# A streaming encoder layer on eight cores: the running streams' attention three head pairs abreast, and the output projection moved into the attention stage

## The chip, the cores and the metric

The kernel runs on one Trainium2 chip, as the same program on all eight cores with different data. A time is the device time of one execution in microseconds (us), that of the slowest core. Each core has five engines that run side by side: TensorE (PE, its weight loads PEld), VectorE (DVE), ScalarE (ACT), GpSimd (POOL) and SyncE (SP), which here only issues DMAs. They wait for one another by semaphores, and each of them works strictly in its own order.

## The reference, cut to what matters

One layer of a hybrid encoder, for a prompt of 2048 frames and for 8 running streams of 16 new frames each, in float32:

```python
h = modulate(rms_norm(x), sh1, sc1)
proj = h @ w_in                       # pooling input u, then q, k, v of 12 heads of 64, forget logits
pool_y, pool_state = pool_mixer(u, pool_hist, pos0, w_pool, pool_scale)
# streams: 1024 cached keys and values and the 16 new ones
att = fox_block(q, k_all, v_all, F_all[:, P:], F_all, P + jnp.arange(T), jnp.arange(P + T))
mix = jnp.concatenate([pool_y, att.reshape(B, T, ATT_WIDTH)], axis=-1)
x = x + g1[:, None, :] * (mix @ w_out)
h2 = modulate(rms_norm(x), sh2, sc2)
ff = jnp.square(jax.nn.relu(h2 @ w_up)) @ w_down
x = x + g2[:, None, :] * ff
```

`fox_block` is softmax attention with the bias fq[t] - fk[s], a running sum of log forget gates. The prompt's attention is causal; the layer returns x, k, v, log f and the pooling history of both.

## The kernel before, in words

Each core owns two of the prompt's sixteen 128-row tiles (256 rows) and one running stream (16 rows), together 272 rows (`ROWS`). Three stages run one behind the other, `mixing`, `out_projection` and `channel_mixing`; between two of them `run` (from L1994 on) frees the semaphores and all engines meet at a barrier. Products in float32 are made of three products of rounded halves (high by high, high by low, low by high), so most weights and activations are split into a `_hi` tile by ACT and a `_lo` tile by DVE.

`mixing` is a loop over 58 steps, written out for every engine in one order by hand. In steps 0 to 50 (`NT` is 51) PE projects one tile of keys and values per step (`project`, 24 products of 512 columns, L1647), in two halves; behind the first half stands one unit of the prompt's attention in three pieces of three successive units: `score` (L1664), `turn` (transposes, L1679), `values` (L1694); then the modulation rows' thin products (`chunk_products`, L105), the second half, and the transposes of the last tile's keys (L1739). DVE takes a tile out of PSUM, norms its keys, finds the lowest logit of the unit, splits; ACT takes the exponentials and the high halves. In steps 51 to 57 the last units run without projections, and the last quarter's pieces are merged by DVE (`merge`, L1490 to L1520, once for each of three groups of heads, at steps 49, 53 and 57).

The running stream's attention is spread over the steps from 32 on as trips of one head pair (`TRIPS`, `stream_pe`), one trip at the end of a step, all through PSUM bank `ps_x`: "now" turns the new queries and keys; then for each of six pairs "first" and "second" (logits against 512 cached keys each, L1194 and L1196) and "third": the new keys' logits (L1199), the values' product of the pair two back (L1204, cached values stationary, 32 columns streaming) and the turning of the probabilities of the pair before (L1210, products with a small diagonal of inverse sums). Before a trip PE waits for DVE to have taken the one before. The last two thirds stand at steps 52 and 53. SP loads keys, values and rows of bias for one pair at a time, each behind a wait for a trip, in the same queue as all other loads; keys have one buffer. SP's loads of a unit's queries and bias rows (`t_qT`, `t_brow`, two buffers) and of weight pieces (`t_raw`, a ring of six) are issued up to two steps ahead.

The weights of the output projection are loaded and split at steps 51 to 56 (three 256 KB pieces a step). At steps 53 and 54 and behind the loop PE turns a merged group of heads (`mix_turn`, L1173), and ACT and DVE split it into `m_hi`, `m_lo`. `out_projection` then makes 192 products (L1846), one tile of 128 output columns after the other; DVE adds the gated product to x (L136, L137) and scales (L1817), ACT squares, PE sums the squares over partitions with eight products by a tile of ones (L1852), then root (L1802), reciprocal (L1823), and the normed input of the channel stage is split (L1789 on POOL, L1833, L1806, L1830). Meanwhile the first two blocks of `w_up` are split. `channel_mixing` makes 768 products up (L1963) and 768 down (L1976).

## Time and profile before

| | us |
| --- | --- |
| three runs | 956.02, 957.98, 1036.01 |
| median | 957.98 |
| profiled execution, device time | 961.32 |
| its span on the slowest core (core 7) | 959.5 |
| spans of the eight cores | 938.1 to 959.5 |

The span is the time from the first to the last instruction of one core; 1.8 us of the device time lie around it. PE is busy for 87% of the span, DVE 57%, ACT 43%, POOL 8%. Rows of the timeline give the start, the duration, the engine, the line, the operation and its tiles; "xN" behind them counts instructions merged into one row, and the bracket tells how long the engine stood idle before it, and what ended that.

### The profile page before, as it was taken

Reading aid. Unit: us, or ns where it says so; the run is one execution under the profiler, and the core shown is the slowest. Engines: PE = TensorE matmul, PEld = TensorE weight load, DVE = VectorE, ACT = ScalarE, POOL = GpSimd, SP = SyncE. Lnnn points to the kernel's source line nnn. Section 1 sums busy time; section 2 is a strip of 40 time slices with the busy share of each in tenths; the row PEclk is TensorE's granted clock in tenths of the full one; section 3 lists DMA queues with packets and bytes.
Section 4 is the critical chain, followed back from the end, with each engine's and each line's share of the span. In section 5 each row is a group of like instructions: output and inputs, shape, how many; then the busy total and the mean of one; then the engine's idle time right before and its main releaser. Section 6 shows DMA issues by size and latency. Waiting matters only on the chain. (4 is left out here: it accounts for less than half of the span.)

```text
span 959.5 us, 15649 instructions; the slowest of 8 cores (938.1 to 959.5 us)
## 1 busy us (share of the span) xinstructions
PE 835.6 (87%) x5807; PEld 701.8 (73%) x5807; DVE 548.2 (57%) x1316; ACT 415.2 (43%) x922; POOL 75.5 (8%) x108
## 2 busy tenths in 40 slices
PE   2579394999969998998999999997839599999998
PEld 0357273677858876776777868876839499999998
DVE  0421658557667757665667565575665466664443
ACT  1332624345546544555465354435332355553331
POOL 0200122112320011100021000000000100000000
PEclk9989797799989999999999898995559799999999
DMA  8774914463523456668776476745403234545553
GB/s 240 251 236 148 247 46 124 114 182 107 155 70 116 147 164 152 191 170 213 185 178 180 115 187 165 223 98 162 134 14 133 87 133 176 176 154 180 174 176 111
DMA packets 75857, 149.04 MB, mean 155 GB/s; under 512 B 9878, under 2 KB 30023, under 8 KB 73733
## 3 DMA queue, kind: packets, MB, share of 16 engines
q1 hardware_dynamic: 74373, 145.89, 53.0%
q0 software_dynamic: 1408, 2.15, 0.7%
q8 instruction: 47, 0.77, 0.3%
q14 instruction: 29, 0.24, 0.1%
HBM read 137.00 MB, written 11.00 MB: 154 GB/s over the span
## 5 line engine op out<-in xcount | busy, mean ns | idle before, releaser
L1647 PE MATMUL bank<-t_w_hi,t_x_hi 128*128 128x512 f32 x384 | 165.0, 430 | 0.0
L1647 PE MATMUL bank<-t_w_lo,t_x_hi 128*128 128x512 f32 x384 | 155.0, 404 | 0.0
L1647 PE MATMUL bank<-t_w_hi,t_x_lo 128*128 128x512 f32 x384 | 154.7, 403 | 0.0
L1647 PEld LDWEIGHTS bank<-t_w_hi,t_x_hi 128*128 128x128 f32 x384 | 75.1, 196 | 32.5 <-DVE t_kvn L1536 9.6
L1647 PEld LDWEIGHTS bank<-t_w_hi,t_x_lo 128*128 128x128 f32 x384 | 74.9, 195 | 17.6
L1647 PEld LDWEIGHTS bank<-t_w_lo,t_x_hi 128*128 128x128 f32 x384 | 75.2, 196 | 13.7 <-issue 0.5
L1963 PE MATMUL c_ps_u<-h_hi,up_hi 128*128 128x272 f32 x256 | 75.3, 294 | 11.2 <-PEq L2001 11.2
L1963 PE MATMUL c_ps_u<-h_hi,up_lo 128*128 128x272 f32 x256 | 74.9, 293 | 0.0
L1963 PE MATMUL c_ps_u<-h_lo,up_hi 128*128 128x272 f32 x256 | 74.6, 291 | 0.0
L1976 PE MATMUL c_ps_d<-c_a_hi,c_dn_hi 128*128 128x272 f32 x256 | 74.2, 290 | 0.0
L1976 PE MATMUL c_ps_d<-c_a_hi,c_dn_lo 128*128 128x272 f32 x256 | 74.1, 289 | 0.0
L1976 PE MATMUL c_ps_d<-c_a_lo,c_dn_hi 128*128 128x272 f32 x256 | 73.7, 288 | 0.0
L1434 ACT ACTIVATE t_ksplit<-t_kvn 128x256 fp32r<-128x256 f32 x48 | 20.0, 417 | 114.0 <-DVE t_kvn L1560 114.0
L1475 DVE TENSOR_TENSOR t_w_lo<-t_raw,t_w_hi 128x512 fp32r<-128x512 f32 x72 | 48.7, 693 | 36.1 <-ACT t_w_hi L1374 36.0
L1931 DVE TENSOR_TENSOR c_dn_lo<-c_dn_raw,c_dn_hi 128x1024 fp32r<-128x1024 f32 x32 | 39.2, 1225 | 43.6 <-ACT c_dn_hi L1908 43.6
L1694 PE MATMUL bank<-t_v,t_pT 128*128 128x128 f32 x408 | 60.7, 298 | 2.3 <-DVE O L1596 2.3
L1908 ACT ACTIVATE c_dn_hi<-c_dn_raw 128x1024 fp32r<-128x1024 f32 x32 | 33.8, 1058 | 55.9 <-PE c_ps_d L1976 55.9
L1451 ACT ACTIVATE t_probs<-t_probs,least 128x128 f32<-128x128 f32 (+2 forms) x84 | 46.1, 550 | 27.3 <-DVE least L1576 25.7
L1963 PEld LDWEIGHTS c_ps_u<-h_hi,up_hi 128*128 128x128 f32 x256 | 49.1, 192 | 11.6 <-issue 11.6
L1694 PEld LDWEIGHTS bank<-t_v,t_pT 128*128 128x128 f32 x408 | 55.4, 211 | 2.5 <-DVE t_pT L1581 2.4
L1536 DVE SCALAR_TENSOR_TENSOR t_kvn<-bank,rstd,t_bias 128x512 f32<-128x512 f32 x48 | 35.8, 746 | 32.8 <-PE bank L1647 28.4
L1739 PEld LDWEIGHTS bank<-ident_r,t_ksplit 128*128 128x128 f32 x192 | 21.4, 143 | 39.0 <-DVE t_ksplit L1562 33.9
(341 smaller groups left out, 1831.3 us busy)
## 6 DMA issues: line engine op xcount, KB each, us to landing
t_raw<-in_w_kv SPq DMA_DIRECT2D x72, 256.0 KB, 5.2
t_raw<-in_w_mod SPq DMA_DIRECT2D x64, 256.0 KB, 3.8
up_raw<-in_w_up SPq DMA_DIRECT2D x16, 1024.0 KB, 5.6
c_dn_raw<-in_w_down SPq DMA_DIRECT2D x32, 512.0 KB, 4.3
t_brow<-brow SPq DMA_DIRECT2D x48, 256.0 KB, 6.2
q_raw<-in_w_mod SPq DMA_DIRECT2D x16, 512.0 KB, 11.6
t_raw<-in_xt SPq DMA_DIRECT2D x32, 256.0 KB, 6.2
q_raw<-in_xt SPq DMA_DIRECT2D x14, 512.0 KB, 11.2
```

Of the source, the lines that this page charges most:

```text
L1434: act.activation(ksplit[:, :, 0, :], by_head(kvn[n % 2][:, 0:GW]), ACT.Copy).then_inc(S["k_hi_ready"], 1)
L1451: act.activation(p, p, ACT.Exp, scale=-1.0, bias=least[:, piece, HG * g + h:HG * g + h + 1], accum_out=total[:, piece, HG * g + h:HG * g + ...
L1475: dve.tensor_tensor(w_at(w_lo, item), raw_of(item)[:], w_at(w_hi, item).bitcast(F32), ALU.subtract).then_inc(S["split_ready"], 1)
L1536: dve.scalar_tensor_tensor(kvn[n % 2][:], ps_kv[(i - 1) % 2][:], keep.rstd[:, 4 * q + s:4 * q + s + 1], bias[:, g, :], ALU.mult, ALU.add). ...
L1647: last = pe.matmul(ps_kv[i % 2][0:m, :], a, c[:, at, :], start=(k == 0 and j == 0), stop=(k == KT - 1 and j == 2))
L1694: last = pe.matmul(ps_o[:, n * P:(n + 1) * P], pT[u % 2][:, part, cols], v[(HG * b + s) % V_RING][:, h, :], start=(s == first and part == ...
L1739: last = pe.transpose(ps_kt[:, h, :], ksplit[:, h].rearrange("p a d -> p (a d)"), keep.ident_r[:])
L1908: act.activation(dn_hi[s % DB][:], dn_raw[s % DB][:], ACT.Copy).then_inc(S["dn_hi_ready"], 1)
L1931: dve.tensor_tensor(dn_lo[s % DB][:], dn_raw[s % DB][:], dn_hi[s % DB][:].bitcast(F32), ALU.subtract).then_inc(S["dn_ready"], 1)
L1963: last = pe.matmul(ps_u[f % 3][:, 0:ROWS], w[s % 2][:, k, i * P:(i + 1) * P], x[:, k, :], start=(k == 0 and j == 0), stop=(k == KT - 1 and ...
L1976: last = pe.matmul(ps_d[d % 3][:, 0:ROWS], w[s % DB][:, i, :], x[:, f, :], start=(f == 0 and j == 0), stop=(f == FT - 1 and j == 2))
```

## The change

In `mixing`, the stream's attention is made for three pairs at a time (`PAIRS` = 3, two groups `NG`), each pair in its own 32 columns of PE's array (`tile_position`). The trips become "now", then "first", "second", "new" for both groups, then "early", "middle", "values", "turned" for both: 15 trips at steps 32 to 46. Probabilities are turned by transposes of 96 rows, the probabilities become the stationary operand of the values' product, and the division by the sums is made on its result. Keys are loaded as 512 columns of three pairs at a time, still into one buffer; values of three pairs have three tiles, two of them in the free end of `O`.

The output projection's weight pieces are split at steps 48, 51 and 52 to 55 (`OUT_SPLIT_AT`) into the key/value weights' tiles. The pooling part and the stream's part are split at step 51, the first two merged groups are turned at steps 51 and 55 through `ps_x`; `merge` is cut into weights and two halves of 128 columns, with the first two groups' second halves a step later. Behind the loop PE makes the 192 products in the order of `end_pe`, with eight banks at once. No product of it stands between the last units. The stage `out_projection` is gone: adding, squaring and a sum of squares on DVE (`end_dve`), the scaling by POOL (`end_pool`), and the split of the first block of `w_up` (high by ACT, low by POOL) are in `mixing`; the norm, the split of its result and that of the second block of `w_up` stand at the start of `channel_mixing`, whose first products wait for the norm's pieces one by one. Some semaphores are shared, and the scratch for POOL's DMAs is halved.

```diff
+MERGED = [BLOCKS[9 + m][1] for m in range(GROUPS)]
+OUT_ORDER = [0, 1] + [2 * g + 2 + half for g in MERGED for half in range(2)]
+OUT_SPLIT_AT = [NT - 3, NT - 2, NT, NT, NT + 1, NT + 2, NT + 3, NT + 4]
...
-        late[NT + n // 3].append(("o", n // 2, n % 2))
+        late[OUT_SPLIT_AT[n // 2]].append(("o", n // 2, n % 2))
...
-TRIPS = [("now", 0)] + [(kind, a) for a in range(PAIRS) for kind in ("first", "second", "third")] + [("third", PAIRS), ("third", PAIRS + 1)]
-TRIP_AT = {X_AT[-1] + 1 + n + (trip[1] >= PAIRS): trip for n, trip in enumerate(TRIPS)}
+NG, PAIRS, CT = 2, 3, PAST // P
+HS = HEADS // NG
+R, PW, PR = HS * NEW, 2 * HD, 2 * NEW
+TRIPS = ([("now", 0)] + [(kind, g) for g in range(NG) for kind in ("first", "second", "new")]
+         + [(kind, g) for g in range(NG) for kind in ("early", "middle", "values", "turned")])
+TRIP_AT = {X_AT[-1] + 1 + n: trip for n, trip in enumerate(TRIPS)}
...
             if kind == "now":
                 sp.wait_ge(E["tripped"], 1)
+                sp.wait_ge(x_out, 48 * len(X_ITEMS))
                 load_values(sp, 0)
                 load_rows(sp, 1)
...
+            if kind == "first":
+                sp.wait_ge(E["tripped"], TRIP_NO[kind, g] + 1)
+                load_keys(sp, g, 1)
+            if kind == "second" and g == 0:
+                sp.wait_ge(E["tripped"], TRIP_NO[kind, g] + 1)
+                load_keys(sp, 1, 0)
+            if kind == "values" and g == 0:
+                sp.wait_ge(E["tripped"], TRIP_NO[kind, g] + 1)
+                load_values(sp, 1)
...
+            if kind in ("first", "second"):
+                pe.wait_ge(E["keys_in"], 16 * (2 * g + (1 if kind == "first" else 2)))
+                for a in range(PAIRS):
+                    last = pe.matmul(ps_x[PR * a:PR * a + PR, :], query_s[:, PAIRS * g + a, :], keys_s[:, a, :], start=True, stop=True,
+                                     tile_position=(0, PR * a))
...
+            if kind == "values":
+                pe.wait_ge(E["values_in"], 32 * PAIRS * (g + 1))
+                for c in range(CT + 1):
+                    rows_of = slice(0, P if c < CT else NEW)
+                    for a in range(PAIRS):
+                        last = pe.matmul(ps_x[PR * a:PR * a + PR, 384:512], turned_p[rows_of, c, PR * a:PR * a + PR], values_s[a][rows_of, c, :],
+                                         start=(c == 0), stop=(c == CT), tile_position=(0, PR * a))
...
+        def end_pe(pe):
+            project_out(pe, range(5), range(6))
+            pe.wait_ge(E["merged"], 5)
+            turn_mixed(pe, 2, (0,), ps_o)
+            project_out(pe, (5,), range(6))
+            pe.wait_ge(E["merged"], 6)
+            pe.wait_ge(E["m_ready"], 5)
+            turn_mixed(pe, 2, (1,), ps_o)
+            project_out(pe, (6,), range(6))
+            project_out(pe, range(7), (6, 7))
+            project_out(pe, (7,), range(8))
...
+            for d in range(KT):
+                dve.wait_ge(E["projected"], d + 1)
+                add_gated(dve, x2T[:, d, :], acc[d], lambda c: keep.part(2, c), xT[:, d, :], d).then_inc(E["x2_ready"], 1)
...
+        def end_pool(pool):
+            pool.wait_ge(E["up_hi_ready"], 1)
+            pool.tensor_tensor(up_lo0[:], up_raw[0][:], up_hi0[:].bitcast(F32), ALU.subtract).then_inc(E["up_ready"], 1)
+            for d in range(KT):
+                pool.wait_ge(E["x2_ready"], d + 1)
+                for c, cols in ((0, slice(0, OWN)), (1, slice(OWN, ROWS))):
+                    scale = keep.part(4, c)[:, d:d + 1].broadcast_to([P, cols.stop - cols.start])
+                    pool.tensor_tensor(h2[:, d, cols], x2T[:, d, cols], scale, ALU.mult)
...
+        def load_up(sp):
+            sp.wait_ge(E["m_ready"], 2)
+            for s in range(2):
+                sp.dma_start(up_raw[s][:], t["w_up"][s]).then_inc(E["up_in"], 16)
...
+            pe.matmul(ps_n[:, 0:ROWS], ones[:], sum2[:], start=True, stop=True).then_inc(S["normed"], 1)
...
+                    if f == 0:
+                        pe.wait_ge(S["h_lo_ready"], 2 * (k + 1))
...
-        run(out_projection, room, x_room, wo_hi, wo_lo, m_hi, m_lo, x2T, h2_hi, h2_lo, up_raw, up_hi, up_lo)
...
+        kept = run(mixing, O)
+        run(channel_mixing, *kept)
```

How the order changes, at three places. On PE, a "third" trip of the kernel before, behind the key transposes (L1739) and ahead of the next step's projection:

```order
L1739 MATMUL bank<-ident_r,t_ksplit 128x128 x4
L1199 MATMUL bank<-s_new_kT,s_query 32x16
L1204 MATMUL bank<-s_turned_p,s_values 128x32 x9
L1210 MATMUL bank<-s_inv_diag,s_logits_139 128x32 x8
L1210 MATMUL bank<-s_inv_diag,s_logits_139 16x32
```

The "values" trip of the changed kernel at the same place of a step, step 41, its first six of 27 products (bank5 is `ps_x`, s_values0 to 2 are the three pairs):

```order
L1887 MATMUL bank2<-ident_r,t_ksplit_122 128x128 x4
L1198 MATMUL bank5<-s_values0_137,s_turned_p_143 32x128
L1198 MATMUL bank5<-s_values1_138,s_turned_p_143 32x128
L1198 MATMUL bank5<-s_values2_139,s_turned_p_143 32x128
L1198 MATMUL bank5<-s_values0_137,s_turned_p_143 32x128
L1198 MATMUL bank5<-s_values1_138,s_turned_p_143 32x128
L1198 MATMUL bank5<-s_values2_139,s_turned_p_143 32x128
```

Nine products of 32 columns for each of six pairs became 27 of 128 columns for each of two groups, and the products by the diagonal are no longer in the trip.

On SP, the loads that follow "now" before, from the unit's loads ahead of them on (L1066 and L1067 are the values of one pair):

```order
L1286 DMA t_qT_128<-qd 128x256
L1293 DMA t_brow_130<-brow 128x512
L1066 DMA s_values<-in_cv 128x8x128
L1067 DMA s_values<-vs_d 16x128
L1061 DMA s_logits_140<-nfs 16x1040 x2
L1249 DMA t_raw_104<-in_w_kv 128x512
```

And now, up to the first load of keys behind "first":

```order
L1083 DMA s_values_137<-in_cv 128x8x128
L1084 DMA s_values_137<-vs_d 16x128
L1083 DMA s_values_138<-in_cv 128x8x128
L1084 DMA s_values_138<-vs_d 16x128
L1083 DMA s_values_139<-in_cv 128x8x128
L1084 DMA s_values_139<-vs_d 16x128
L1077 DMA s_logits_142<-nfs 16x1040 x6
L1388 DMA t_raw_104<-in_w_kv 128x512
L1388 DMA t_raw_105<-in_w_kv 128x512
L1388 DMA t_raw_106<-in_w_mod 128x512
L1388 DMA t_raw_107<-in_w_mod 128x512
L1427 DMA t_qT_129<-qd 128x256
```

Three pairs' values and six heads' rows now stand in one piece ahead of a step's weight pieces, queries and bias rows; the keys' load for "second" (L1073) follows two rows behind.

On PE, the end of `mixing` before: the last unit, the last turned group, the stage's end (the two branches) and the first products of the projection:

```order
L1694 MATMUL bank7<-t_v7_117,t_pT1_135 128x128 x2
L1173 MATMUL bank2<-ident,O 128x128 x4
L282 UNCONDITIONAL_BRANCH
L1839 UNCONDITIONAL_BRANCH
L1846 MATMUL o_ps_o0<-m_hi_153,wo_hi_151 128x272
L1846 MATMUL o_ps_o0<-m_lo_154,wo_hi_151 128x272
```

The same place now, from the last unit on:

```order
L1840 MATMUL bank7<-t_v7_117,t_pT1_135 128x128 x2
L1267 MATMUL bank0<-m_hi_157,t_w_hi_98 128x272
L1267 MATMUL bank0<-m_lo_158,t_w_hi_98 128x272
L1267 MATMUL bank0<-m_hi_157,t_w_lo_99 128x272
L1267 MATMUL bank1<-m_hi_157,t_w_hi_98 128x272
```

Ninety products of six chunks and five banks stand there ahead of the first half of the last group's transposes (L1240):

```order
L1267 MATMUL bank3<-m_hi_157,t_w_hi_98 128x272
L1267 MATMUL bank3<-m_lo_158,t_w_hi_98 128x272
L1267 MATMUL bank3<-m_hi_157,t_w_lo_99 128x272
L1240 MATMUL bank7<-ident,O 128x128 x2
L1267 MATMUL bank6<-m_hi_157,t_w_hi_98 128x272
```

The projection moved ahead of the last group's transposes and of the barrier; a half of that group is turned between two banks' products.

## Rows read from the trace of the kernel before

**Rows 1.** By stretch: us, busy us of PE, PEld, DVE, ACT, POOL, then PEclk, DMA share, GB/s.
```profile
452.10:652.60 200.50, 197.85 (x1289) 155.90 (x1288) 127.22 (x393) 94.12 (x254) 9.54 (x13) 0.95 0.64 166
652.60:705.00 52.40, 40.18 (x195) 37.50 (x193) 34.45 (x105) 23.46 (x65) 0.00 (x0) 0.50 0.44 131
705.00:718.30 13.30, 1.11 (x4) 0.71 (x4) 8.78 (x23) 0.85 (x2) 0.00 (x0) 0.50 0.00 0
718.30:744.80 26.50, 26.46 (x191) 26.49 (x192) 12.24 (x31) 7.92 (x10) 0.00 (x0) 0.90 0.33 122
744.80:760.00 15.20, 3.97 (x19) 3.00 (x18) 10.94 (x25) 6.07 (x19) 3.47 (x4) 0.70 0.00 0
```

**Rows 2.** PE's groups by line in 452 to 653 us: count, busy us, mean ns, idle.
```profile
L1210 PE MATMUL bank<-s_inv_diag,s_logits 32*128 32x32 f32 (+1 forms) x90 | 12.9, 294 | 0.0
L1204 PE MATMUL bank<-s_turned_p,s_values 128*128 128x32 f32 (+1 forms) x72 | 9.2, 278 | 0.0
L1194 PE MATMUL bank<-s_keys,s_query 128*32 128x512 f32 x12 | 6.3, 605 | 0.0
L1196 PE MATMUL bank<-s_keys,s_query 128*32 128x512 f32 x12 | 6.3, 604 | 0.0
```

**Rows 3.** PE's timeline in one third trip and the next step's projection.
```profile
539.89 2.31 PE L1204 MATMUL bank<-s_turned_p,s_values 128*128 128x32 f32 x18
542.04 3.26 PE L1210 MATMUL bank<-s_inv_diag,s_logits 32*128 32x32 f32 x18
...
545.83 0.63 PE L1647 MATMUL bank<-t_w_lo,t_x_hi 128*128 128x512 f32 x1
...
549.82 0.40 PE L1647 MATMUL bank<-t_w_hi,t_x_lo 128*128 128x512 f32 x1
```

**Rows 4.** PE's timeline: one step's thin products, in four column groups.
```profile
642.87 0.62 PE L105 MATMUL bank<-t_raw,cT 128*2 128x128 f32 x16
```

**Rows 5.** DMA issues: KB each, median us to landing.
```profile
s_keys<-in_ckT SPq DMA_DIRECT2D x6, 512.0 KB, 8.1
s_values<-in_cv SPq DMA_DIRECT2D x6, 512.0 KB, 7.0
s_logits<-nfs SPq DMA_DIRECT2D x12, 65.0 KB, 5.9
```

**Rows 6.** PE's waits in 652.6 to 765 us: us in total, times, longest.
```profile
PE bank L1664 <- DMA t_qT<-qd: 5.2, 1, 5.2
PE bank L1204 <- DVE modT L122: 2.7, 1, 2.7
```

**Rows 7.** DVE's timeline: the last merge, its first full-width row and its last.
```profile
708.03 0.96 DVE L1510 TENSOR_TENSOR O<-O,gap 128x768 f32<-128x768 f32 x1
...
712.97 0.88 DVE L1520 TENSOR_TENSOR O<-O 128x256 f32<-128x256 f32 x2
```

**Rows 8.** PE's timeline from the last turned group to the output projection.
```profile
714.07 1.11 PE L1173 MATMUL bank<-ident,O 128*128 128x128 f32 x4 [9.10 <-DVEq L1625]
718.34 0.57 PE L1846 MATMUL o_ps_o<-m_hi,wo_hi 128*128 128x272 f32 x1 [3.16 <-PEq L2001]
...
723.64 0.29 PE L1846 MATMUL o_ps_o<-m_hi,wo_lo 128*128 128x272 f32 x1
```

**Rows 9.** Timeline of all engines through the norm.
```profile
748.80 0.49 ACT L1802 ACTIVATE room<-o_ps_n,eps 128x272 f32<-128x272 f32 x1 [2.58 <-PE o_ps_n L1852]
749.33 1.85 DVE L1823 RECIPROCAL room<-room 128x272 f32<-128x272 f32 x1 [3.03 <-ACT room L1802]
751.33 3.47 POOL L1789 TENSOR_TENSOR room<-room 128x272 f32<-128x272 f32 x4 [131.38 <-DVE room L1823]
...
752.49 2.74 DVE L1830 SCALAR_TENSOR_TENSOR h_lo<-room,modT,h_hi 128x256 fp32r<-128x256 f32 x4
...
755.50 1.16 DVE L1830 SCALAR_TENSOR_TENSOR h_lo<-room,modT,h_hi 128x256 fp32r<-128x256 f32 x4
...
759.98 1.28 ACT L1898 ACT_TABLE_LOAD   x1 [1.62 <-PEq L2001]
```

## What the change will do to the time

> **What bounds the kernel now.** I read first the busy time by stretch, then PE's groups by line and its timeline, then DVE's timeline where PE is idle, last the DMA issues. The stretches [rows 1] show three limits. From 452 to 653 us (steps 33 to 50) PE is busy 197.85 of 200.5 us: there PE's own work sets the time, and its clock is 0.95 on average. From 653 to 705 us (the last units) PE works 40 of 52 us, all of it at the lower level, 0.50, and DVE is busy 34.5. From 705 to 760 us the work hops: merge on DVE with PE idle, 26.5 us of products, then 15.2 us of norm with PE nearly idle. Behind 760 us come the channel stage's products, which the change leaves as they are. What shortens one of the first three moves the end by as much.
>
> **The stream on PE in steps 33 to 50.** It takes 12.9 us for the products by the diagonal, 9.2 for the values, twice 6.3 for the keys: 34.7 us in all [rows 2]; the few small ones ("now", the new keys) stay. That price is not all. A third trip is 18 and 18 records of 32 columns, 2.31 and 3.26 us long, and behind it a projection product lasts 0.63 us where it later lasts 0.40, until 549.8 [rows 3]. A mean of 0.95 between levels 1 and 0.5 is a tenth of 200.5 us at the lower level, 20 us, which does 10 us of work: 10 us are lost to the clock.
>
> What comes instead: four key trips. A pair's trip costs 6.3/6 = 1.05 us now; three abreast cost 1.05 if column groups overlap, three times that if they don't. That they do is read from the rows' products: 16 records of 128 columns in four column groups take 0.62 us, 0.039 us each [rows 4], while a record of 512 key columns takes 1.05/2 = 0.52, so 0.13 for 128. A values' trip has 27 products, 54 records: 2.1 us by the first price, 7.0 by the second. I take 2.6, near the row that has column groups. Eighteen transposes, by four in 1.11 us at the lower level [rows 8], so 0.14 each at the full one, take 2.5. Sum 4.2 + 5.2 + 2.5 = 12 us (up to 12.6 + 14 + 2.5 = 29). So 23 us go (6 to 23). Of the clock's 10 us I count 7 back (0 to 10): the long trips of 5.5 us become ones of 2.6. DVE's and ACT's stream work shrinks with the trips, beside PE: nothing on the path.
>
> Against these 30 us stand new waits; now PE is idle 2.65 us there. A step without a trip costs (200.5 - 34.7 - 10 - 2.7)/18 = 8.5 us. The keys for "second" are issued only when "first" is done, as there is one buffer, and needed a step later, 8.5 to 9.5 us. Now 512 KB land in 8.1 us [rows 5]; 768 KB take 8.1 plus 256 KB at 166 GB/s [rows 1], 9.7, or in proportion 12.2: a wait of 0 to 3.5 us in each of two places, I take 2 each. Behind "now" and behind the first "values" three pairs' values stand in one piece in SP's queue, 1.56 MB, the first time with 0.39 MB of rows [rows 5]: at 166 GB/s 9 to 12 us of transfer. Queued behind are that step's weight pieces and a unit's queries and bias rows, for which PE's `score` and with it the whole in-order queue wait. Their lead is about a step: I count 2 us at each place (0 to 8). Each wait can bring the lower clock: 2 us. At steps 48 to 50 DVE gets four weight pieces and the merge in two steps, and PE must wait for its keys: 3 us (0 to 6). Together 13. **First term: 30 - 13 = 17 us off, -7 to 33.**
>
> **The last units, 52.4 us.** Two thirds, at the lower clock, leave, and with them 2.7 us of wait; the 5.2 us for a unit's queries [rows 6] fall to the trips' SP waits and a crowd of weight pieces, and go too. But DVE becomes the limit. Its 34.5 us lose some 4 (the stream's copies, four of sixteen weight pieces), gain half of a merge's wide part, which runs from 708.03 to 713.9 [rows 7], so 3.5 with its fixed costs, because the first group's second half now runs over from step 50; 2 for halving the others; and keep some 10 of the 18 us in which it waits for ACT and PE, since score, exponential, transposes and split of a unit still follow one another. 34.5 - 4 + 3.5 + 2 + 10 = 46. The two loads of `w_up`, 2 MB ahead of the last unit's queries in SP's queue, are hidden by the second merge in steps 53 and 54; uncovered they cost 5. **Second term: 6 us off, 0 to 14.**
>
> **From the last merge to the channel stage, 55.0 us (705 to 760).** The 192 products start with the merge instead of 13.3 us behind its start [rows 1]. They took 26.5 us, the first 5 at the lower clock [rows 8]: again so, plus transposes, 28; the merge, which ends 8.9 us behind the last units [rows 7], lies beside the first 90. But the seven first tiles now end within 2.7 us of one another, and DVE has for each an addition in two pieces, 0.6 by half of L1830's 1.16 [rows 9], and a sum of squares, some 0.5: with eight tiles it ends 4 us behind PE, at 32. POOL's scaling (0.87 us a tile) stands beside it, and beside POOL the DVE row of four pieces takes 2.74 instead of 1.16 [rows 9]: 3 us more, 35. Now the barrier, some 2 (3.16 us of PE idle with a split in it [rows 8]); the table load of 1.28, hidden now behind the projection, and exposed; root and reciprocal 2.4 [rows 9] with a us of gaps: 42. The norm's split ran from 751.2 to 760: 8 more, 50, but the first 24 channel products run along with it instead of taking 5.4 us at the lower clock behind it: worth a start at 45. Block two of `w_up` is split behind the norm, 4 us, while PE has 24 more products: hidden. **Third term: 10 us off, 4 to 14.**
>
> The Trainium skill, "SBUF — State Buffer", section "Summary: rules for kernel authors", says that where DVE reads two SBUF inputs while GpSimd reads SBUF, the second to issue blocks until the first is done. Rows 9 bear it out in kind: 2.74 against 1.16 us. Taken fully, each POOL product stands in DVE's chain, eight times 0.87 = 7 us instead of my 3, and the sum below would end 4 us later, at 929.
>
> **The sum.** 17 + 6 + 10 = 33 us. The profiled execution took 961.3: 928.3. The runs' median is 958.0, 3.3 lower: **925 us**. A measurement of this kernel tells about 2% from no change, 19 us: below 939 is faster, above 977 slower.
>
> **The rivals.**
> - Transfers take the stream's gain. If the queue behind the keys and values makes PE wait at six places by 3 us instead of four by 2, with the lower clock after each, some 2 us, 30 us of waits replace my 13, and the first term falls to 0: 942. For it: one key buffer and a queue in order [rows 5]; against: a DMA share of 0.64 [rows 1].
> - The change doesn't do what it says: three pairs are not abreast. Keys cost 12.6, values 14: the first term loses 17 us, 942. Against it [rows 4]; but that row has two stationary columns, here there are 32.
> - All covers hold: no new waits, the clock stays up: 961.3 becomes 908 with the first term at 30, the second at 10, the third at 10; on the median 905.
> - Slower: the units' queries and rows, behind the stream's bulk in SP's queue, come late at each step of 33 to 46. Each late step costs a wait of some 4 us and 2 us of lower clock behind it (24 products' first half at 0.63 for 0.40 [rows 3]). All fourteen cost 84 us; 13 are counted: 925 + 71 = 996. It decides from nine such steps on, where 54 us eat the 46 that the three terms give without waits. For it: a ring of six and two buffers already run less than a step ahead, and 5.2 us were once lost so [rows 6]; against: 2.65 us idle in 200 [rows 1].
>
> **How the numbers follow.** The forecast has 0.57, the first rival 0.15, the second 0.1, the third 0.13, the last 0.05. The forecast's own range from its terms is 908 to 940. The whole range runs from a little under the third rival to a little over the first two: 900 to 950; about 2 in 10 lie outside. Faster by over 2%: nearly all of the forecast (0.52), all of the third rival, a third of the first two (0.08), together 0.75; slower 0.05; within 2% 0.2.
>
> **What would show it.** Right: keys' trips near 1.1 us for three pairs, values' near 2.6, clock near 0.98 in steps 33 to 46; PE's first output product at the start of the last merge; one table load behind the single barrier; last unit to channel products some 10 us shorter. Wrong: "second" trips or `score` waiting for DMA by several us, long chains of 0.63 us products, a values' trip of 6 us, DVE's additions stretched to over 2 us a tile beside POOL, or a longer stretch of last units with DVE idle.

## The result, and the profile after

| | before | after |
| --- | --- | --- |
| executions | 20 | 20 |
| median, us | 961.99 | 950.65 |
| lowest and highest, us | 956.02 to 1039.89 | 941.71 to 962.26 |
| ratio, 95% interval | | 0.9881 (0.9861 to 0.9902) |
| profiled execution, device time, us | 961.32 | 950.5 |
| its span on the slowest core, us | 959.5 (core 7) | 948.7 (core 3) |
| spans of the eight cores, us | 938.1 to 959.5 | 928.8 to 948.7 |

The change gives 11.3 us (1.2% of 962) where 33 were forecast: a gain that is clear of the noise, but under 2%. 950.65 lies just outside the stated range of 900 to 950. In some executions the cores of one die run at a lower clock and take longer; the ratios leave these out, and where an experiment has too few others, its stages are read from the trace.

The slowest cores of the two profiles are different cores, and the time until step 33, which the change leaves alone, differs by up to 16 us among the cores. So stages are compared as means over the eight cores. The table is worked out from each core's records on PE: the first projection product of step 33, the last product before step 51, the last unit's values, the first and the last output product, the first channel product.

| stage, mean of eight cores, us | before | forecast | after |
| --- | --- | --- | --- |
| opening to step 32 | 442.2 | 442.2 | 441.6 |
| steps 33 to 50 (first term) | 198.8 | 181.8 | 204.2 |
| of it PE idle | 2.9 | | 30.7 |
| of it granted clock, mean | 0.95 | 0.98 | 0.91 |
| last units (second term) | 53.3 | 47.3 | 51.5 |
| last unit to channel stage (third term) | 54.9 | 44.9 | 38.9 |
| channel stage | 199.3 | 199.3 | 200.3 |
| span | 948.5 | 915.5 | 936.5 |

On the slowest core of after, by stretch (us, then busy us and instructions of PE, PEld, DVE, ACT, POOL, then PEclk, DMA share, GB/s); the first four stretches answer to [rows 1]:

```profile
439.00:654.70 215.70, 176.83 (x1243) 140.10 (x1241) 117.48 (x353) 90.13 (x242) 10.42 (x9) 0.89 0.64 159
654.70:708.90 54.20, 28.42 (x140) 25.94 (x140) 37.36 (x115) 22.86 (x70) 0.00 (x0) 0.54 0.60 154
708.90:735.60 26.70, 26.70 (x197) 26.50 (x196) 15.72 (x52) 5.21 (x10) 9.01 (x11) 0.92 0.03 13
735.60:748.20 12.60, 1.29 (x3) 0.50 (x2) 7.80 (x15) 5.27 (x13) 5.92 (x11) 0.70 0.23 83
```

In the first stretch PE works 177 us where it worked 198, and yet the stretch is longer: 39 us are idle on this core. The third and the fourth show the output projection beside the merge and a shorter norm.

**The stream's own work on PE** is what was forecast. Groups by line of that stretch on PE (count, busy us, mean ns, then idle time ahead and its releaser), in place of [rows 2]:

```profile
L1181 PE MATMUL bank<-s_keys,s_query 128*32 128x512 f32 x24 | 6.0, 830 | 25.1 <-DMA s_keys<-in_ckT 25.1
L1198 PE MATMUL bank<-s_values,s_turned_p 128*32 128x128 f32 (+1 forms) x108 | 4.6, 275 | 0.0
L1170 PE MATMUL bank<-ident,s_logits 96*128 96x96 f32 (+1 forms) x18 | 2.2, 252 | 0.0
L1201 PE MATMUL bank<-ident,s_out 96*128 96x96 f32 x2 | 0.5, 272 | 0.0
```

**Where the gain went** stands at the end of the first row: 25.1 us of idle time ahead of the keys' products. PE's timeline at the four key trips (start, duration, the bracket is the idle time and its releaser), and a product behind one of them:

```profile
447.51 1.06 PE L1181 MATMUL bank<-s_keys,s_query 128*32 128x512 f32 x6
...
474.91 1.93 PE L1181 MATMUL bank<-s_keys,s_query 128*32 128x512 f32 x6 [17.85 <-DMA s_keys<-in_ckT]
...
477.36 0.63 PE L1793 MATMUL bank<-t_w_lo,t_x_hi 128*128 128x512 f32 x1
...
495.95 1.06 PE L1181 MATMUL bank<-s_keys,s_query 128*32 128x512 f32 x6
...
512.82 1.93 PE L1181 MATMUL bank<-s_keys,s_query 128*32 128x512 f32 x6 [7.23 <-DMA s_keys<-in_ckT]
```

Three pairs abreast cost 1.06 us, as one pair did. But both "second" trips wait, 17.85 and 7.23 us, and then run at the lower of the two clock levels (1.2 GHz: 1.93 for 1.06), with the projection's first products at 0.63 instead of 0.40 behind them. On the eight cores the first wait is 15.0 to 17.9 us, the second 4.1 to 7.2; together they are 21.7 us in the mean.

SP's timeline shows why the first is so long:

```profile
445.05 0.58 SPq L1084 DMA_DIRECT2D s_values<-vs_d  x1
445.67 3.27 SPq L1083 DMA_DIRECT2D s_values<-in_cv  x1
448.99 6.23 SPq L1084 DMA_DIRECT2D s_values<-vs_d  x1
...
456.91 2.72 SPq L1077 DMA_DIRECT2D s_logits<-nfs  x6
...
462.49 0.43 SPq L1073 DMA_DIRECT2D s_keys<-in_ckT  x1
...
498.74 3.31 SPq L1388 DMA_DIRECT2D t_raw<-in_w_mod  x2
...
503.05 0.44 SPq L1073 DMA_DIRECT2D s_keys<-in_ckT  x1
```

"First" ends at 448.6. The keys for "second" are issued at 462.5, 14 us later: until 459.6 SP is still issuing what stands behind "now", three pairs' values and six heads' rows, and two of these issues take 3.27 and 6.23 us instead of some 0.5; then come four weight pieces and a unit's loads. From issue to the products it is 12.4 us. For the second group nothing of that bulk is ahead, the issue comes 6 us behind the trip (first ends at 497.0, issue at 503.05), and the wait is 7.2. There SP stands at two weight pieces until DVE's splits free places in the ring of six (at 498.7 and 501.7); the merged row at 498.74 is these two. In both cases SP had not waited for the trip; it came late to the load.

**The last units.** PE waits 18.0 us a core ahead of the units' scores, where it was 6.0 before; 15.0 of them (5.7 before) end with the landing of a unit's queries (`t_qT`). Four of these waits on core 3, and below them SP:

```profile
658.83 0.48 PE L1810 MATMUL bank<-t_kT,t_qT 128*128 128x128 f32 x1 [4.15 <-DMA t_qT<-qd]
...
674.91 0.47 PE L1810 MATMUL bank<-t_kT,t_qT 128*128 128x128 f32 x1 [8.58 <-DMA t_qT<-qd]
...
687.24 0.48 PE L1810 MATMUL bank<-t_kT,t_qT 128*128 128x128 f32 x1 [3.27 <-DMA t_qT<-qd]
...
695.45 0.47 PE L1810 MATMUL bank<-t_kT,t_qT 128*128 128x128 f32 x1 [4.20 <-DMA t_qT<-qd]
```

```profile
642.94 9.08 SPq L1388 DMA_DIRECT2D t_raw<-in_w_out  x4
652.06 0.43 SPq L1427 DMA_DIRECT2D t_qT<-qd  x1
...
663.44 0.81 SPq L1388 DMA_DIRECT2D t_raw<-in_w_out  x2
664.29 0.43 SPq L1427 DMA_DIRECT2D t_qT<-qd  x1
```

The queries of the first two waits are issued directly behind output-weight pieces, and these come when the ring of six has a free place. The merged row at 642.94 is four pieces over 9 us; the queries behind them arrive in time for 658.83 only. SP's waits from 600 to 700 us (total, times, longest):

```profile
SPq L1388 <- PE bank L105: 44.1, 6, 10.4
```

So the queue waits for PE to use up the modulation pieces, and PE waits for queries that stand behind that wait. The other two waits have other loads ahead of them: the queries for 687.24 are issued at 676.48, when PE has freed their buffer, and land 10.7 us later; those for 695.45 are issued at 685.05, behind the two loads of `w_up`, and land 10.4 us later.

**The end.** DVE's timeline at the last output tiles, POOL's scaling beside it:

```profile
734.72 0.47 DVE L136 SCALAR_TENSOR_TENSOR x2T<-bank,modT,xT 128x256 f32<-128x256 f32 x1
735.12 0.22 DVE L137 SCALAR_TENSOR_TENSOR x2T<-bank,modT,xT 128x16 f32<-128x16 f32 x1
735.26 0.49 DVE L1324 TENSOR_TENSOR sum<-sum,sq 128x272 f32<-128x272 f32 x1
...
737.15 0.48 DVE L1324 TENSOR_TENSOR sum<-sum,sq 128x272 f32<-128x272 f32 x1
737.74 0.84 DVE L1327 TENSOR_TENSOR sum<-sum,sq 128x272 f32<-128x272 f32 x1
```

```profile
731.19 7.45 POOL L1336 TENSOR_TENSOR h<-x2T,modT 128x256 f32<-128x256 f32 x16 [1.71 <-DVE x2T L137]
```

The additions keep 0.47 and 0.22 us beside POOL, the sums take 0.48 or 0.49; only the last sum is stretched, to 0.84. Then the norm, one row of each step, in place of [rows 9]:

```profile
741.25 1.28 ACT L1950 ACT_TABLE_LOAD   x1 [3.56 <-PEq L2085]
...
741.57 1.27 PE L2035 MATMUL c_ps_n<-sum,c_ones 128*128 128x272 f32 x2 [5.95 <-DVE c_ones L1986]
742.88 0.49 ACT L1952 ACTIVATE c_rms<-c_ps_n,eps 128x272 f32<-128x272 f32 x1 [0.34 <-PE c_ps_n L2035]
743.39 1.85 DVE L1988 RECIPROCAL c_rms<-c_rms 128x272 f32<-128x272 f32 x1 [1.89 <-ACT c_rms L1952]
...
748.24 0.60 PE L2046 MATMUL c_ps_u<-c_h_hi,up_hi 128*128 128x272 f32 x1 [5.40 <-DVE c_h_lo L1994]
```

The last unit ends at 709.1, the channel stage starts at 748.24: 39.2 us where 45 were forecast.

### The profile page after: what moved, and what is told of

It reads as the page before. It is cut to its first block and busy times, and to the rows that moved or that the text cites. A ratio compares the mean times of both kernels' runs of the same rounds, so it can differ in the third digit from the quotient of the medians.

```text
span 948.7 us, 15399 instructions; the slowest of 8 cores (928.8 to 948.7 us)
## 1 busy us (share of the span) xinstructions
PE 800.3 (84%) x5705; PEld 672.5 (71%) x5705; DVE 540.2 (57%) x1292; ACT 410.4 (43%) x914; POOL 88.0 (9%) x120
## 5 line engine op out<-in xcount | busy, mean ns | idle before, releaser
L1793 PEld LDWEIGHTS bank<-t_w_hi,t_x_hi 128*128 128x128 f32 x384 | 75.3, 196 | 27.3 <-issue 10.1
L2009 DVE TENSOR_TENSOR c_dn_lo<-c_dn_raw,c_dn_hi 128x1024 fp32r<-128x1024 f32 x32 | 39.2, 1225 | 43.7 <-ACT c_dn_hi L1968 43.7
L1593 ACT ACTIVATE t_probs<-t_probs,least 128x128 f32<-128x128 f32 (+2 forms) x84 | 46.2, 551 | 41.0 <-DVE least L1721 39.5
L1721 DVE CUSTOM_DVE_ANT_0 t_probs<-bank,t_brow 128x128 f32<-128x128 f32 (+2 forms) x84 | 37.4, 477 | 39.7 <-DMA t_brow<-brow 22.6
L1810 PE MATMUL bank<-t_kT,t_qT 128*128 128x128 f32 (+2 forms) x84 | 29.8, 362 | 35.5 <-DMA t_qT<-qd 35.5
L1447 POOL TENSOR_TENSOR t_raw<-t_raw,modT 128x512 f32<-128x512 f32 x32 | 34.4, 1096 | 193.0 <-DMA t_raw<-in_xt 192.9
L1553 ACT ACTIVATE t_kT<-bank 128x512 fp32r<-128x512 f32 x48 | 28.4, 592 | 47.2 <-PE bank L1887 47.0
L2059 PEld LDWEIGHTS c_ps_d<-c_a_hi,c_dn_hi 128*128 128x128 f32 x256 | 48.3, 189 | 0.0
```

Source lines behind the costliest of these rows:

```text
L1447: pool.tensor_tensor(x, x, wide[:, 4 * item[2]:4 * item[2] + 4, :], ALU.mult).then_inc(S["scaled"], 1)
L1593: act.activation(p, p, ACT.Exp, scale=-1.0, bias=least[:, piece, HG * g + h:HG * g + h + 1], accum_out=total[:, piece, HG * g + h:HG * g + ...
L1721: dve.tensor_tensor_reduce(out=out, in0=src, in1=brow[u % UR][:, keys], scale=-1.0, scalar=3e38, op0=ALU.add, op1=ALU.min, accum_out=least ...
L1793: last = pe.matmul(ps_kv[i % 2][0:m, :], a, c[:, at, :], start=(k == 0 and j == 0), stop=(k == KT - 1 and j == 2))
L1810: pe.matmul(o, qT[u % UR][:, idx, 0, :], kT[b % 2][:, h, keys], start=True, stop=False)
L2009: dve.tensor_tensor(dn_lo[s % DB][:], dn_raw[s % DB][:], dn_hi[s % DB][:].bitcast(F32), ALU.subtract).then_inc(S["dn_ready"], 1)
```

## The experiments

Ten kernels, in three groups; each group shared its runs of the kernel before. The stage means are worked out as above, and "after" stands for the changed kernel. e8 changes the end alone and is not in the table.

| mean of eight cores, us | steps 33 to 50 | of it idle | clock | last units | span |
| --- | --- | --- | --- | --- | --- |
| before | 198.8 | 2.9 | 0.95 | 53.3 | 948.5 |
| after | 204.2 | 30.7 | 0.91 | 51.5 | 936.5 |
| e1, bulk late | 195.0 | 20.9 | 0.93 | 50.0 | 925.9 |
| e2, two key buffers | 183.0 | 11.8 | 0.96 | 50.7 | 914.0 |
| e3, units first | 197.6 | 26.3 | 0.92 | 46.9 | 927.9 |
| e4, up weights late | 203.2 | 28.8 | 0.91 | 49.3 | 937.2 |
| e5, e2 and units first | 176.7 | 8.4 | 0.98 | 46.9 | 904.8 |
| e6, e5 with the stream's loads last | 181.2 | 12.0 | 0.96 | 46.9 | 910.6 |
| e7, e6 with shorter splits | 177.8 | 10.1 | 0.97 | 46.4 | 905.3 |
| e9, e5 with narrow merges | 176.3 | 8.4 | 0.98 | 41.1 | 897.9 |
| e10, e5 with values one pair a step | 172.7 | 6.3 | 0.99 | 46.9 | 900.4 |

**The bulk behind "now" moved away.**

```diff
             if kind == "now":
...
-                load_values(sp, 0)
-                load_rows(sp, 1)
             if kind == "first":
...
                 load_keys(sp, g, 1)
+                if g == 0:
+                    load_rows(sp, 1)
-            if kind == "second" and g == 0:
+            if kind == "second":
                 sp.wait_ge(E["tripped"], TRIP_NO[kind, g] + 1)
-                load_keys(sp, 1, 0)
+                if g == 0:
+                    load_keys(sp, 1, 0)
+                else:
+                    load_values(sp, 0)
```

> The changed kernel, with one edit of the order of SP's loads: the values of the first three pairs and the second group's rows of bias are no longer issued behind 'now' (step 32) but behind the key trips: the rows behind the second keys' load, the values behind the second group's 'second' (step 37, four steps before they are used). Theory A (the queue): in the changed kernel's trace the keys of the first 'second' trip were issued 15 us behind the end of 'first', since SP was still issuing 1.56 MB of values and 0.39 MB of rows, and PE waited 15.0 to 17.9 us for them, against 4 to 7 us for the second group's, which have no such bulk ahead. Then the first wait falls to the size of the second, 4 to 7 us, both together to 8 to 14 us instead of 19 to 25, and the time to about 938 us. Theory B (one buffer): the load can't start before 'first' is done and 768 KB take longer than a step, whatever stands ahead: both waits stay within 3 us of what they were, and the time at 948 to 952 us.

Measured: the ratio to before is 0.9756 (0.9654 to 0.9858), the profiled execution 937.4 us. PE's key waits are 12.8 us a core instead of 21.7: the first falls to 6.8 to 8.9 us, the second stays at 4.4 to 6.0. PE's waits on core 3 in steps 33 to 50 (total, times, longest):

```profile
PE bank L1184 <- DMA s_keys<-in_ckT: 12.4, 2, 6.8
PE bank L1813 <- DMA t_qT<-qd: 7.3, 1, 7.3
```

Theory A holds for what the bulk adds, 8.9 us of 21.7. (In e3, e4 and e8, which leave the key trips alone, the key waits are 20.0, 20.0 and 19.4 us, so this share is good to about 2 us.) The rest isn't the bulk: on core 3 SP still issues the keys 7 us behind "first" (462.06 against 455.1), and they land 8.4 us later.

**Two key buffers.**

```diff
+        keys_b = Shelf(nc, "s_", nc.sbuf_base - 12 * KIB, 6 * KIB).put("keys_b", [P, PAIRS, W])
...
             if kind == "now":
...
-                load_values(sp, 0)
+                load_keys(sp, 0, 1)
                 load_rows(sp, 1)
-            if kind == "first":
+            if kind == "first" and g == 0:
                 sp.wait_ge(E["tripped"], TRIP_NO[kind, g] + 1)
-                load_keys(sp, g, 1)
-            if kind == "second" and g == 0:
+                load_keys(sp, 1, 0)
+            if kind == "second":
                 sp.wait_ge(E["tripped"], TRIP_NO[kind, g] + 1)
-                load_keys(sp, 1, 0)
+                if g == 0:
+                    load_keys(sp, 1, 1)
+                else:
+                    load_values(sp, 0)
...
```

> The changed kernel with a second buffer for keys (in the place of two of the values' tiles, which are loaded behind the second group's 'second' instead of behind 'now'): the second half of a group's keys is loaded a trip earlier and no longer waits for 'first'. If the new key waits are what the first term of the prediction missed, they go to under 2 us in all, PE's idle time in steps 33 to 50 falls from 26 to 39 us a core to 5 to 16 us (what is left are the units' queries), the clock of that stretch rises from 0.91 to about 0.95, and the time falls by 21 us of waits and some 3 us of clock, to 925 to 930 us. By theory A alone (the bulk ahead in the queue) the run with the bulk moved would already have that, within 4 us; by theory B (one buffer) all of it is here and none there. By a rival (the DMA engines are full, and what isn't waited for at the keys is waited for at the queries or values) the key waits go, t_qT's or the values' rise by as much, and the time stays over 942 us.

Measured: the profiled execution took 927.6 us; too few executions for an interval, though every one of its four, 927.6 to 945.7, lies below the lowest of before in that group, 954.7. Key waits are 0.5 us a core, idle time in steps 33 to 50 is 11.8 us, the stretch is 21.2 us shorter. The four key trips all take 1.06 us; the third row here is what is left of 25.1 us on core 3:

```profile
PE bank L1816 <- DMA t_qT<-qd: 10.6, 5, 5.5
PE bank L1893 <- DVE t_ksplit L1713: 1.4, 1, 1.4
PE bank L1187 <- DMA s_keys_b<-in_ckT: 0.9, 1, 0.9
```

So neither theory was the whole: moving the bulk gives 9 us of the stretch, the second buffer 12 more. The rival of full DMA engines falls, since the queries' waits rose by only 1.5 us there (8.2 to 9.7).

**The units' queries ahead of the weight pieces**, from step 47 on.

```diff
-                if 0 <= i + 2 < STEPS:
-                    for item in EARLY[i + 2] + MODS[i + 2] + LATE[i + 2]:
+                first = i + 2 >= 47
+                if not first:
+                    for item in (EARLY[i + 2] + MODS[i + 2] + LATE[i + 2]) if 0 <= i + 2 < STEPS else ():
                         load(item)
-                late_stores(sp, i)
+                    late_stores(sp, i)
                 if i + 2 in UNIT_AT:
...
                     sp.dma_start(brow[u % UR][:], row.broadcast_to([P, W])).then_inc(row_in[u % UR], 16)
+                if first:
+                    for item in (EARLY[i + 2] + MODS[i + 2] + LATE[i + 2]) if 0 <= i + 2 < STEPS else ():
+                        load(item)
+                    late_stores(sp, i)
```

> The changed kernel with SP's loads of a unit's queries and bias rows issued ahead of the same step's weight pieces, from the loads for step 47 on. Theory C (order of the queue): in the last units PE waits for t_qT 16 to 25 us in all, because SP holds the queries behind output-weight pieces that wait for a free place in the ring of six, which DVE frees only when the units go on. Then these waits fall under 8 us, the stretch from step 51 to the last unit falls from 51.5 to about 42 us (then DVE sets it, by the prediction's 46), and the time to 938 to 942 us. Rival D (transfers): the queries land 7 to 11 us behind their issue because other traffic fills the engines, wherever they stand in the queue: waits stay over 14 us and the time within 4 us. Rival E: weight pieces come later and their splits hold DVE and the end: the output products wait and the time rises.

Measured, in the profiled execution's stages: the last units take 46.9 us on all eight cores, within 0.02, where they took 47.6 to 54.4, and PE's waits ahead of the scores fall from 18.0 to 10.5 us. Theory C holds for the wait, and rivals D and E fall: the output products and the norm take what they took, 25.9 and 12.6 us. But the floor is the prediction's 46, not the 42 that I expected here, and the time is a miss: 947.4 us in the profiled execution, the least of six, where 938 to 942 were expected. The queries' name still stands at a wait of 5.9 us (core 1):

```profile
PE bank L1892 <- DVE t_ksplit L1712: 6.9, 1, 6.9
PE bank L1815 <- DMA t_qT<-qd: 5.9, 1, 5.9
PE bank L1815 <- issue: 3.8, 1, 3.8
```

but DVE's timeline there shows a second reason:

```profile
662.36 0.56 DVE L1660 TENSOR_TENSOR O<-O,gap 128x384 f32<-128x384 f32 x1
...
663.62 1.91 DVE L1666 SCALAR_TENSOR_TENSOR O<-O,picks 128x128 f32<-128x128 f32 x6
665.57 0.62 DVE L1670 TENSOR_TENSOR O<-O 128x128 f32<-128x128 f32 x2
666.59 0.29 DVE L1726 CUSTOM_DVE_ANT_0 t_probs<-bank,t_brow 128x128 f32<-128x128 f32 x1 [0.40 <-DVE O L1670]
```

The score at 667.59 needs the lowest logits of the unit before it (L1726, 666.59 to 667.45), which stood behind a merge half in DVE's queue; the queries land at 667.46, at the same moment. On cores 0, 2 and 3 the wait carries the name of these lowest logits, 5.9 us long on core 0, and the stage takes the same 46.9.

**The up weights' load at the end of the loop.** The edit moves `load_up(sp)` from step 53 behind the last unit's loads.

> The changed kernel with the 2 MB of the first two blocks of the up weights loaded behind the last unit's queries instead of at step 53 ahead of the last units' ones. The prediction took these loads as hidden by the merge and priced them at 5 us if uncovered. If they delay the last two units' queries (PE waits for t_qT 3.3 and 4.2 us there on core 3), the last units get 4 to 7 us shorter and the time falls to 944 to 947 us, as long as the first block's split is still done by the norm (POOL's split of it ends at 729.5 us, ACT's is ahead of that; the channel products start at 748 us, so some 15 us of room). If they are hidden: within 2 us. If the split becomes late: the stretch from the last output product to the channel stage rises over 12.6 us.

Measured: ratio 0.985 (0.9757 to 0.9943), no different from after. The last units are 2.1 us shorter in the mean, the norm stage keeps 12.6 us. So these 2 MB cost some 2 us, which is less than the cores differ (46.2 to 52.3); "hidden" was nearly right. What the queries cost did change: waits that end with their landing fall from 15.0 to 5.2 us, but some 5 us of waiting for DVE's lowest logits stand in their place.

**Both edits**, the units first now from step 35 on.

> The run with two key buffers, and in addition the units' queries and bias rows issued ahead of the same step's weight pieces, for the loads of steps 35 to 57. What the two edits gave apart (measured as means over the cores: steps 33 to 50 shorter by 21.2 us with two buffers, the last units by 4.5 us with the units first) adds up if they are two separate waits: the mean span falls from 936 to about 910 us, the time of the undisturbed runs to 915 to 922 us, and the last units take 46.9 us on every core. If one wait only takes the other's place (rival: the DMA engines are the limit of the stretch), the mean span stays over 917 us. The wait of 3 to 8 us for t_qT at step 44 stays here, since the values' bulk is still issued ahead of the queries.

Measured: ratio to before 0.9539 (0.9466 to 0.9613), median 917.1 us. The two gains add, and a third comes to them: the mean span is 904.8, 31.7 us under after, where 26 were expected; the last units take 46.9 us, and steps 33 to 50 are 6.3 us shorter than in e2, since the queries come first there too and no longer keep PE waiting (9.7 us a core in e2, 0.5 here). That the wait at step 44 would stay was wrong: the queries are now early, and what comes late behind the values is the weight pieces (4.7 us a core at the modulation products), as these rows of core 3 show:

```profile
PE bank L105 <- DMA t_raw<-in_w_mod: 4.4, 4, 2.3
PE bank L1898 <- DVE t_ksplit L1718: 2.3, 2, 1.4
```

**The stream's loads last in their step.**

```diff
-                stream_loads(sp, i)
                 first = i + 2 >= 35
                 if not first:
+                    stream_loads(sp, i)
+                if not first:
...
                 if first:
...
+                    stream_loads(sp, i)
```

> As the run before it (two key buffers, units first), and in addition the stream's own loads issued as the last of a step's, behind the queries and the weight pieces. If the wait for t_qT at step 44 (2.3 to 8.1 us on the cores of the changed kernel) comes from the second group's values standing ahead in SP's queue, it goes, and the mean of steps 33 to 50 is 3 to 6 us shorter than in the run before; if it comes from the transfer itself (1.5 MB on the same 16 engines, wherever it stands), it stays within 2 us or moves to the next step.

Measured: ratio 0.9646 (0.9571 to 0.9721), and steps 33 to 50 are 4.5 us longer than in the run before it, not shorter. The keys for the first "second" are now the late ones: PE waits 5.3 to 9.7 us for them at step 34 on all cores, though they have a buffer of their own. The wait for queries that this edit was to remove was already gone in e5; here the load that was put last became the late one.

**Shorter splits on DVE** (of the low halves of eight output-weight pieces only 32 of 512 columns).

> As the run with the stream's loads last, but DVE computes only 32 of 512 columns of the low halves of eight of the output weights' pieces that are split in steps 51 to 54 (the low halves' other columns are left out, so the output projection is computed without them). It takes some 8 x 0.55 = 4.4 us of work off DVE in the last units and nothing else. If DVE is the limit of the last units once the queries come in time (the prediction's second term said that DVE becomes the limit, at 46 us; with the units first all eight cores took 46.9), the stretch from step 51 to the last unit falls from 46.9 by 3 to 4.4 us. If the chain of score, exponential, transposes and products is the limit, or the loads are, it falls by under 1 us.

Measured: the last units take 46.4 us instead of 46.9, while DVE's busy time in them falls from 37.4 to 34.0. 3.4 us less work on DVE gave 0.6 us: the sum of DVE's work is not the limit.

**The scaling back from POOL to DVE.**

```diff
                 add_gated(dve, x2T[:, d, :], acc[d], lambda c: keep.part(2, c), xT[:, d, :], d).then_inc(E["x2_ready"], 1)
+                dve.wait_ge(E["x2_ready"], d + 1)
+                for c, cols in ((0, slice(0, OWN)), (1, slice(OWN, ROWS))):
+                    dve.tensor_scalar(h2[:, d, cols], x2T[:, d, cols], keep.part(4, c)[:, d:d + 1], None, ALU.mult)
...
-                    pool.tensor_tensor(h2[:, d, cols], x2T[:, d, cols], scale, ALU.mult)
```

> The changed kernel with the scaling of the normed input given back from POOL to DVE (16 instructions behind DVE's additions). The prediction's third term took 3 us of contention between POOL's scaling and DVE's additions; the changed kernel's trace shows the additions at 0.47 and 0.22 us beside POOL, as they are without it, and only the last sum stretched, from 0.48 to 0.84. If contention cost 3 us, giving the scaling back would cost only some 2 us net (8 x 0.6 us more on DVE, of which four tiles lie behind the last products, less 3 of contention). If contention costs next to nothing there, DVE gets 8 x 0.5 = 4 us and more behind the last product, and the stretch from the last output product to the first channel product (12.6 us) rises by 4 to 5 us.

Measured, in that stage: 15.06 us from the last output product to the channel stage instead of 12.62, on all cores. The 2.4 us look like the first case, but the rows (core 5) decide for the second:

```profile
727.18 0.22 DVE L137 SCALAR_TENSOR_TENSOR x2T<-bank,modT,xT 128x16 f32<-128x16 f32 x1
727.44 0.50 DVE L1320 TENSOR_SCALAR h<-x2T,modT 128x256 f32<-128x256 f32 x2
727.84 0.43 DVE L1327 TENSOR_TENSOR sum<-sum,sq 128x272 f32<-128x272 f32 x1
728.38 0.44 DVE L1330 TENSOR_TENSOR sum<-sum,sq 128x272 f32<-128x272 f32 x1
```

Without POOL the additions last the same, each sum 0.43 instead of 0.48, the last one 0.44 instead of 0.84: contention cost 6 x 0.05 + 0.40 = 0.7 us in all. A tile's scaling takes 0.50 us on DVE, 4.0 in all, so DVE ends 3.4 us later behind the last product (6.3 against 3.0). What I did not expect is that the way from there to the channel stage is 0.9 shorter: the barrier is passed 1.9 us behind DVE's last sum, not 2.8.

**Narrow merges** (4 of each head's 64 columns).

```diff
-                piece = lambda n, k: O[:, n:n + k, cols].rearrange("p n (h d) -> p n h d", d=HD)
-                wide = lambda x, k: x.unsqueeze(3).broadcast_to([P, k, 2, HD])
+                whole_cols = cols
+                piece = lambda n, k: O[:, n:n + k, whole_cols].rearrange("p n (h d) -> p n h d", d=HD)[:, :, :, 0:4]
+                wide = lambda x, k: x.unsqueeze(3).broadcast_to([P, k, 2, 4])
+                cols = slice(cols.start, cols.start + 4)
```

> The run with two key buffers and the units first, but DVE merges only 4 of each head's 64 columns (of the merged pieces' sums all but these are left out, so the last quarter's attention output is not merged beyond them); every instruction of the merge stays, at a twentieth of its width. Shortening the low halves' splits by 4.4 us of DVE work moved the last units by 0.6 us only. Theory F (the merges): what holds the last units at 46.9 us are the merge halves, 3.9 us each, in DVE's queue ahead of a unit's lowest logits (PE idle 5.9 and 2.5 us beside them, and part of the 5 to 7 us at the key transposes). Then three of them inside the stretch shrink from 3.9 to some 2 us, and the stretch falls by 4 to 6 us. Rival G (the chain of a unit: score, lowest logit, exponential, transposes, split, values): the stretch falls by under 1.5 us.

Measured: the last units fall from 46.9 to 41.1 us in the mean (40.3 to 42.6), DVE's busy time in them from 37.4 to 31.5. Theory F holds: the merge halves, where they stand in DVE's queue, are 5.8 us of that stage. 3.8 of these are idle time of PE (20.3 to 16.5 us a core); the other 2.0 are the same products at a higher mean clock (0.59 instead of 0.53). And what the merge had hidden comes out: on core 3 PE now stands idle 7.0 us for the last unit's queries, which are issued behind the two loads of `w_up` and land 12.1 us later.

**The values one pair a step.**

```diff
-                    load_values(sp, 0)
-            if kind == "values" and g == 0:
...
-                load_values(sp, 1)
+            for pair, trip in enumerate((("second", 1), ("new", 1), ("early", 0))):
+                if (kind, g) == trip:
+                    load_values(sp, 0, pair)
+            for pair, trip in enumerate((("values", 0), ("turned", 0), ("early", 1))):
+                if (kind, g) == trip:
+                    sp.wait_ge(E["tripped"], TRIP_NO["values", 0] + 1)
+                    load_values(sp, 1, pair)
```

> The run with two key buffers and the units first, and in addition the values loaded one pair a step (steps 37 to 39 and 41 to 43) instead of three pairs at once. What PE still waits for in steps 33 to 50 is mostly weight pieces behind the values' bulk (4.7 us a core at the modulation rows' products). If the bulk in one piece is the cause, half of the idle time there (8.4 us a core) goes and the mean span falls from 904.8 by 3 to 6 us. If the engines of the DMAs are simply full at that time, it stays within 2 us.

Measured: steps 33 to 50 are 4.0 us shorter than in e5 and the mean span is 900.4, 4.4 less; the idle time fell by 2.1 us, a quarter and not half. The profiled execution took 908.2 us; there are too few others for an interval. This is the fastest of the kernels here that leave nothing out.

## Why the prediction was wrong

**The step that failed** is in the first term: "The keys for 'second' are issued only when 'first' is done ... a wait of 0 to 3.5 us in each of two places, I take 2 each." The transfer was sized well: 9.7 to 12.2 us were worked out, and from issue to products it took 12.4 and 9.8. What was missed is when it starts. I let SP issue the load at the end of "first"; SP came to it 14 and 6 us later. In the same paragraph the values and rows behind "now" are counted, 1.56 and 0.39 MB, 9 to 12 us of transfer, but I asked only who of the units waits behind them, and the next load of the stream stands behind them too. 21.7 us instead of 4; e1 splits them into 8.9 for the bulk and 12.8 for one buffer behind a late queue, e2 takes all but 0.5 us away.

**The other waits of that term** were of the right kind and order. Behind "values" PE waits 2.3 to 7.8 us for queries at step 44, where 2 (0 to 8) were counted; with smaller waits the queries took 8.2 us in the mean of steps 33 to 50, counted were 4 at two places, one of which is the bulk at "now", whose wait fell on the keys.

**The clock** was counted as 7 us won; none was won. PE's busy time fell from 195.9 to 173.5 us, 22.4, which is what the stream's work alone accounts for: 34.7 [rows 2] against 4 x 1.06 + 2 x 2.29 + 2 x 1.12 + 0.54 = 11.6 at the full clock, 23.1 (forecast: 12 and 23). The mean clock went down, from 0.95 to 0.91. Where the waits are gone it does come back: in e5 PE is busy 168.3 us at 0.98, which is 4.5 us beyond the stream's work. So the clock follows the waits, and should have stood in the sum as their consequence, not as a gain of its own.

**First term**: 22.4 - 27.8 of new idle time = 5.4 us lost, against 17 won. This is the first rival's mechanism ("Transfers take the stream's gain", 942, chance 0.15), but with most of the loss at two places rather than at six, and more than its price. Its condition, late loads behind one buffer in a queue that is worked in order, deserved more of the chance. That pairs might not be abreast fell at once (1.06 us a trip), "all covers hold" too. The slower rival needed nine late steps of fourteen; the key trips and step 44 were the late ones on every core.

**Second term**: 6 us forecast, 1.8 measured. "The 5.2 us for a unit's queries ... go too" failed: in the mean of the cores 5.7 us became 15.0, for the crowd of weight pieces is just what stands ahead of them in SP's queue. With the queries first the stage takes 46.9, near the 46 worked out (DVE busy 37.4 us there, 36 forecast, and 9.5 of waiting, 10 forecast). But the reason given for it, DVE's work, is only half right: e7 took 3.4 us of that work away and won 0.6, e9 took 5.9 from the merges and won 5.8, 2.0 of it by the clock. What counts is which work stands ahead of a unit's lowest logits, as the rows of e3 show it for a merge half.

**Third term**: 10 us forecast, 16.0 measured in the three stretches (54.9 to 38.9), 1.0 of it given back in the channel stage, which I did not trace. The mechanism was right: products beside the merge, one barrier, one table load in the open, and from DVE's last sum to the channel stage 9.7 us against 10. Over-priced were the products with the transposes (26.1 in the mean, not 28), DVE's end behind PE (3.0 us with contention, not 4 + 3). The 3 us of contention were a misreading of [rows 9]: there DVE's operation reads two tiles in SBUF. The additions read one operand from PSUM and stay at 0.47 us; of the sums, which read two tiles in SBUF, only the last is held up.

The Trainium skill, "SBUF — State Buffer", section "Summary: rules for kernel authors", says that where a DVE instruction has two SBUF inputs while GpSimd reads SBUF, the second to issue waits until the first is done. The trace agrees for the additions, which have one such input and keep 0.47 and 0.22 us, and for the last sum, which has two, starts inside a row of POOL and takes 0.84. It shows less for the six sums before it: they have two such inputs as well, start 0.2 us ahead of the end of a POOL row, and take 0.48 or 0.49 instead of 0.43. So the prediction's sum by the rule, 929, which put all of POOL's time into DVE's chain, falls: by e8 the contention is 0.7 us in all.

**The sum**, as means: -5.4 + 1.8 + 16.0 - 1.0 + 0.6 (opening) = 12.0, and the spans differ by 948.5 - 936.5 = 12.0. The forecast's 33 was 22 off in the first term, 4 in the second, and 5 the other way in the last. The gain in the third term beyond its price hid 5 us of what the first lost, which was luck. With the queue mended (e10) the same change gives 48.1 us of the mean span. Two sums of the prediction are wrong beside that: the third rival's 30 + 10 + 10 from 961.3 give 911 and not 908, so 908 and not 905 on the median, and the chances of a gain over 2% add up to 0.73, not 0.75. Neither changes the forecast.

What stays open: why two issues of SP took 3.27 and 6.23 us. It is no accident: the small load of the second pair's values takes 3.5 to 6.4 us to issue behind "now" on all eight cores, and 2.5 to 5.3 in e2 at both places where three pairs stand in one piece; with one pair a step (e10) it takes 0.6 to 1.4, and the small loads of the kernel before at most 1.1. So it goes with the bulk. What fills up there was not tried, nor what the channel stage's extra 1.0 us is.

## What to carry to other kernels

Before pricing a transfer, find when its issue comes up: walk the issuing engine's queue from the event that frees the buffer, with every load ahead of it and every wait inside it, and take the transfer from there. A restructuring that saves an engine's work by making loads larger and fewer needs the buffers to fetch them a trip earlier, or it turns the saved work into waits; here a second buffer in a place that lay unused until later, queries put ahead of weight pieces, and values fetched pair by pair were worth three times what the change gave by itself. Here the clock that was lost behind waits came back only with the waits.

## What the runs showed of the hardware that was not expected

One DMA issue on SP, for 8 KB, occupied the queue for 6.23 us, and one for 512 KB 3.27, where the same instructions take some 0.5 us in the rows around them. The first of these took 3.5 to 6.4 us on the eight cores; in e10, with the values loaded one pair a step, it took 0.6 us, and no small load of values more than 2.2. The Trainium skill, "DMA: Bandwidth & Descriptors", section "Issuing engines are not separate DMA queues", says that the sequencer's time to start a DMA is usually small against the DMA itself; in these two rows it is not, and the measurement decides: behind loads of 512 KB the issue itself was a wait of several us here, and everything behind it in the queue was late.
